# A hybrid decoder block on eight cores: token tiles cut by features and loaded between the retention's weights, and the MLP's clip moved to ScalarE

## The chip, the cores and the metric

The kernel runs on the 8 cores of one Trainium2 chip. Each core has its own engines: TensorE (PE: matmuls; PEld is its weight load), VectorE (DVE), ScalarE (ACT), GpSimd (POOL) and SyncE (SP), which issues the DMAs here. The metric is the device time of one execution in microseconds, that of the slowest core. Lower is better.

## What is computed

One layer of a hybrid decoder. 16 learned meta tokens are put ahead of 1,024 tokens of 1,024 features, so there are 1,040 rows.

```
u    = RMSNorm(h)
proj = u @ w_in                      # q, k, v of attention and retention, gates
h   += (sig(g_a) * P_a(DiffAttn(u)) + sig(g_r) * P_r(Retention(u))) @ w_out
u    = RMSNorm(h)
h   += square(relu(u @ w_up)) @ w_down
out  = RMSNorm(h)[:, 16:]
```

DiffAttn has 8 heads of two softmax maps each, with ALiBi distances, causal; its output is (p0 - lambda * p1) V. Retention has 4 heads with a decay in place of the softmax. The MLP is 4,096 wide. All is float32.

## The kernel before

Each core computes 128 query rows (16 of each block of 128) against all keys. No products with K or V are stored: the retention and attention take P U first (the probabilities times the normed tokens, in steps retU and daU), and the weights of V after (retV, daV). So the tokens themselves are operands of the sums over tokens. They stand in memory in eight tiles x 0 to x 7 of 128 x 1,024; x j holds the 128 tokens of block j with all their features. A sum retU d makes feature tile d (128 features) from columns d of all eight tiles and the meta tokens xm; daU d does the same for attention.

Float32 products are done in three passes of fp32r operands. Every tile of weights or tokens (128 x 1,024, 512 KB) is therefore split: ScalarE rounds the raw tile to a high part (w_hi, L919 by the helper `copy`), VectorE subtracts it for the low part (w_lo, L541), and TensorE multiplies high by high, low by high and high by low (L554 to L556). x 7, the last block, is not split: `last_block_pass` (L695) takes it as it is, in one matmul.

The order of all work is one list, PLAN, of 279 steps of TensorE. The part that the change touches reads, with K (h, q) a quarter of the keys of head h, S (h, c) the scores of head h's map c, T h the transposes of its combined map, gate (g, k) tile k of gate g:

```
... gate 2,0  S 5,0  gate 2,1  S 5,1  K 7,0..3  T 5  gate 2,2  S 6,0  gate 2,3  S 6,1  gate 2,4 .. 2,7
T 6  gate 3,0  S 7,0  gate 3,1  S 7,1  gate 3,2 .. 3,7  T 7
retU 0  retU 1  retV 0,0  retV 0,1  retU 2  retV 1,0  retV 1,1 ... retU 7 ...  retV 7,1
daU, daV, wr (retention's projection), wd (attention's), wo, then up and down of the MLP in four chunks
```

All engines run through PLAN in order. TensorE raises pe_step after each step; ScalarE and VectorE do what a step's result asks for when it has ended (`ended`). After S (h, c) VectorE adds the distances and takes the maximum (logits, L1246), ScalarE takes the exponential; after S (h, 1) VectorE also makes the low part of the next head's keys (ks, L1165, two instructions). It combines the two maps of head 6 at gate (2,5) and of head 7 at gate (3,4) (L1257 to L1265). After T h both copy their share into a_raw; S (h + 1, 0) waits for both. The rounding of the retention's probabilities (p_hi, p_lo) is at gates (3,3), (3,5) and (3,6). After retU d ScalarE makes pur_hi, VectorE pur_lo. At retU 3 ScalarE applies sigmoid and silu to the gates.

Loads are issued by SP in the order of STREAM: each tile when TensorE is about to use it for the first time by PLAN, and the token tiles after the gates that TOKENS_AFTER names. SP waits, tile by tile, until the step that last used the place has ended, then issues. The places of weights are a ring of 4 slots and some regions that are free for a while. Token tile j lies where the transposed tokens of feature tile j stood, whose last use is K (7, j // 2). In this part gate (2,3) takes the slot that K (6,3) frees, (2,4) that of gate (2,0), (2,5) that of gate (2,1), (2,6) that of K (7,3), (2,7) that of (2,2), (3,0) that of (2,3), (3,1) and (3,2) those of S (6,1), (3,3) that of (2,5), (3,7) that of (3,2); the tiles of the retention's V take, two by two, the slots freed by gates (3,3) to (3,6) and then those of the V tiles two pairs back.

When a tile is split is worked out ahead by `place_tiles`: it gives each step a cost in ns, each transfer 1,460 ns in a queue and 2,200 of latency (5,500 more for a token tile), and puts ScalarE's and VectorE's instruction at the step where the tile should have landed, at the latest SPLIT_NS (4,500) ahead of its first use for the high and LOW_NS (3,000) for the low part. For token tiles that first use was retU 0 for all.

In the MLP (`up` steps) VectorE clips half a chunk of 512 features out of PSUM at zero (L1397), waits for itself, and squares it (L1398); fT transposes it. ScalarE had no part in it but for one sum of squares after (up, 0, 7).

Of the kernel before, what the change touches and what calls it, by code (L numbers as in the profile page):

```python
# [32 lines left out]
P = 128  # L33
# [98 lines left out]
TOKENS_AFTER = {("gate", 2 + (n + 2) // KT, (n + 2) % KT): (n,) for n in range(BLOCKS)}  # L132
# [30 lines left out]
def is_plain(tile):  # L163

    return tile[0] == "daV" or tile == ("x", LAST_BLOCK)
# [24 lines left out]
def place_tiles(opens, closes, whole):  # L190
# [9 lines left out]
    for tile in STREAM:  # L200
        if tile[0] == "x":

            behind[tile] = STEP[("K", DA_HEADS - 1, tile[1] // 2)]
            latest, needed = ahead(STEP[("retU", 0)], SPLIT_NS), ahead(STEP[("retU", 0)], LOW_NS)
# [69 lines left out]
    "uT_hi": "ScalarE rounded it, transposed", "uT_lo": "its rest is there",  # L274
    "f_out": "VectorE squared half a chunk of hidden features", "fT_hi": "ScalarE rounded them, transposed",
# [5 lines left out]
def build(nc, t):  # L281
    ctx = ExitStack()
    with ctx:
# [84 lines left out]
        for k in range(KT):  # L368
# [3 lines left out]
            x_hi.append(at(f"x_hi{k}", o, [D], F32R))  # L372
            x_raw.append(at(f"x_raw{k}", o + PITCH, [D]))
            x_lo.append(at(f"x_lo{k}", o + PITCH, [D], F32R))
# [162 lines left out]
        def low_part(eng, engine, tile):  # L537

            hi, lo, raw = split(tile)
            eng.wait_ge(S["w_hi"], hi_count[tile])  # L540
            return engine.tensor_tensor(lo[:, :], raw[:, :], hi[:, :].bitcast(F32), ALU.subtract)  # L541
# [4 lines left out]
        def _(pe):  # L546
# [133 lines left out]
            def tokens_ready(j):  # L680
                if j == LAST_BLOCK:
                    pe.wait_ge(S[f"xt_in{j}"], 32)
                elif j < BLOCKS:
                    engine, count = low_count["x", j]
                    pe.wait_ge(S[f"lo_{engine}"], count)
                else:
                    pe.wait_ge(S["xm_lo"], 1)

            def tokens(j, d):
                cols = slice(d * P, (d + 1) * P)  # L690
                return x_hi[j][:, cols], x_lo[j][:, cols]

            def last_block_pass(out, d, probs):

                nc.tensor.matmul(out, x_raw[LAST_BLOCK][:, d * P:(d + 1) * P], probs, start=False, stop=False)  # L695
# [5 lines left out]
            def ret_sum(d):  # L701

                pe.wait_ge(S["pur_lo"], d - 1) if d >= 2 else pe.wait_ge(S["kf"], DA_HEADS)
                for j in KEYS:
                    if d == 0:
                        tokens_ready(j)
                        pe.wait_ge(S["p_lo"], (1, 1, 2, 2, 3, 3, 3, 3, 4)[j])
                    out = ret_met(psum[:, d % 2, :], j)
# [205 lines left out]
        def _(act):  # L914
# [6 lines left out]
            def high_part(tile):  # L921
# [5 lines left out]
                copy(hi[:, :], raw[:, :]).then_inc(S["w_hi"], 1)  # L927
# [56 lines left out]
            def run(step):  # L984
# [77 lines left out]
                elif step == ("up", 0, KT - 1):  # L1062
# [526 lines left out]
```

## Time and profile before

| | us |
|---|---|
| runs (3) | 607.22 median, 606.03 to 607.61 |
| the profiled execution | 606.49 |
| its span, slowest core (4) | 604.7 |
| spans of all cores | 598.4 to 604.7 |
| PE busy | 543.5 (90%) |
| DVE busy | 398.2 (66%) |
| ACT busy | 316.1 (52%) |
| DMA | 110.17 MB, mean 182 GB/s |

The span is from the first to the last instruction of a core; all rows below are of core 4. Busy time of PE counts matmuls whose ends are modelled, and PEclk is the mean clock granted to TensorE as a share of 2.4 GHz. An idle time is given with what ended it.

### The profile page before, as it was taken

To read this page: it belongs to the slowest core of one execution; us is meant where nothing else is said; L and a number is where in the kernel's file an instruction comes from. 1 tells how busy PE (TensorE), PEld (TensorE's weight loads), DVE (VectorE), ACT (ScalarE), POOL (GpSimd) and SP (SyncE) were. 2 spreads that over 40 slices of the span, in tenths; PEclk is the share of its full clock that TensorE was granted. 3 is DMA by queue.
4 is the path that set the end of the run, shared out by engine and by line. 5 is a ranking of instruction groups with operands and counts; after the bars stand their busy time and mean duration, and the time that the engine had idled before them with its cause. 6 is when DMAs were issued, how large, how long until landed. Compare 5 with 4: busy or idle time off the path is not lost.

```text
span 604.7 us, 6953 instructions; the slowest of 8 cores (598.4 to 604.7 us)
## 1 busy us (share of the span) xinstructions
PE 543.5 (90%) x2730; PEld 452.7 (75%) x2730; DVE 398.2 (66%) x528; ACT 316.1 (52%) x408; POOL 0.2 (0%) x4
## 2 busy tenths in 40 slices
PE   1997776999999999996979999999996979999994
PEld 1995554897888987894658888888895657777783
DVE  3997767213647765658898655431128979998995
ACT  4864576103634354427686955221126557866782
POOL 0000000000000000000000000000000000000000
PEclk9997989899899999999899999999998999999999
DMA  7955667104422133059652555222269999999991
GB/s 229 327 179 153 214 182 222 40 1 138 142 105 67 39 105 106 0 163 298 234 201 75 176 188 190 104 70 98 77 211 331 325 314 289 340 336 307 335 338 38
DMA packets 30385, 110.17 MB, mean 182 GB/s; under 512 B 3504, under 2 KB 3760, under 8 KB 30224
## 3 DMA queue, kind: packets, MB, share of 16 engines
q1 hardware_dynamic: 30352, 109.72, 55.3%
q8 instruction: 22, 0.36, 0.3%
q14 instruction: 11, 0.09, 0.1%
HBM read 109.19 MB, written 0.52 MB: 181 GB/s over the span
## 4 chain that ended last, share of the span: by engine, by line
PE 68%; DVE 17%; ACT 6%; DMA 4%; issue 3%; SPq 1%; DVEq 0%; ACTq 0%
PE psum L554 20%; PE psum L555 19%; PE psum L556 19%; DVE w_lo L541 8%; DMA w_raw<-in_w 3%; PE psum L670 2%; PE psum L669 2%; ACT w_hi L919 2%; PE psum L775 2%; DMA xt_raw<-in_xt 2%; PE psum L578 1%; DVE ks L1165 1%; PE psum L676 1%; PE psum L699 1%; ACT ks L919 1%
## 5 line engine op out<-in xcount | busy, mean ns | idle before, releaser
L541 DVE TENSOR_TENSOR w_lo<-w_raw,w_hi 128x1024 fp32r<-128x1024 f32 x176 | 207.7, 1220 | 36.4 <-ACT w_hi L919 35.0
L919 ACT ACTIVATE w_hi<-w_raw 128x1024 fp32r<-128x1024 f32 x176 | 179.0, 1055 | 49.0 <-DMA w_raw<-in_w 48.8
L554 PE MATMUL psum<-xt_hi,w_hi 128*128 128x348 f32 x192 | 63.0, 328 | 12.1 <-DVE xt_lo L1173 12.1
L555 PE MATMUL psum<-xt_lo,w_hi 128*128 128x348 f32 x192 | 62.2, 324 | 0.0
L556 PE MATMUL psum<-xt_hi,w_lo 128*128 128x348 f32 x192 | 62.1, 324 | 0.0
L554 PE MATMUL psum<-w_hi,xo_hi 128*128 128x512 f32 x96 | 43.3, 451 | 13.6 <-DVE w_lo L541 12.4
L554 PEld LDWEIGHTS psum<-xt_hi,w_hi 128*128 128x128 f32 x192 | 36.5, 190 | 13.7 <-issue 12.8
L1246 DVE CUSTOM_DVE_ANT_0 z<-psum,bias 128x1044 f32<-128x1044 f32 x16 | 19.9, 1245 | 31.7 <-PE psum L670 31.7
L555 PE MATMUL psum<-w_lo,xo_hi 128*128 128x512 f32 x96 | 40.0, 417 | 0.0
L556 PE MATMUL psum<-w_hi,xo_lo 128*128 128x512 f32 x96 | 39.9, 416 | 0.0
L1349 DVE TENSOR_SCALAR pud<-psum,vecs 128x512 f32<-128x512 f32 x8 | 6.0, 750 | 49.2 <-PE psum L699 49.2
L919 ACT ACTIVATE pud<-psum,vecs 128x512 f32<-128x512 f32 x8 | 5.5, 689 | 61.5 <-PE psum L699 61.5
L555 PEld LDWEIGHTS psum<-xt_lo,w_hi 128*128 128x128 f32 x192 | 36.5, 190 | 0.0
L556 PEld LDWEIGHTS psum<-xt_hi,w_lo 128*128 128x128 f32 x192 | 36.5, 190 | 0.0
L554 PEld LDWEIGHTS psum<-w_hi,xo_hi 128*128 128x128 f32 x96 | 19.5, 203 | 22.1 <-DVE w_lo L541 15.0
L981 ACT ACTIVATE z<-z,few 128x1044 f32<-128x1044 f32 x16 | 18.7, 1167 | 27.3 <-DVE few L1251 24.9
L554 PE MATMUL psum<-a_hi,x_hi 128*128 128x512 f32 (+2 forms) x88 | 31.7, 360 | 0.0
L556 PE MATMUL psum<-a_hi,x_lo 128*128 128x512 f32 (+2 forms) x88 | 31.3, 355 | 0.0
L555 PE MATMUL psum<-a_lo,x_hi 128*128 128x512 f32 (+2 forms) x88 | 31.2, 355 | 0.0
L919 ACT ACTIVATE a_raw<-psum,few 128x96 f32<-128x96 f32 (+3 forms) x40 | 10.3, 351 | 35.5 <-PE psum L676 35.5
L554 PE MATMUL psum<-w_hi,fT_hi 128*128 128x512 f32 x64 | 25.3, 396 | 2.1 <-DVE w_lo L541 2.1
L554 PE MATMUL psum<-w_hi,uT_hi 128*128 128x512 f32 x64 | 25.6, 400 | 1.8 <-DVE w_lo L541 1.2
(205 smaller groups left out, 1127.7 us busy)
## 6 DMA issues: line engine op xcount, KB each, us to landing
w_raw<-in_w SPq DMA_DIRECT2D x184, 512.0 KB, 7.4
xt_raw<-in_xt SPq DMA_DIRECT2D x8, 522.0 KB, 12.4
x_raw<-in_w SPq DMA_DIRECT2D x8, 512.0 KB, 11.2
decay<-in_decay SPq DMA_DIRECT2D x1, 1504.0 KB, 10.1
bias<-in_dist SPq DMA_DIRECT2D x1, 522.0 KB, 3.9
xo_raw<-in_xo SPq DMA_DIRECT2D x1, 512.0 KB, 17.5
x_res<-in_x_own SPq DMA_DIRECT2D x1, 512.0 KB, 5.9
g_fin<-in_g_fin SPq DMA_DIRECT2D x1, 512.0 KB, 10.8
```

The costliest lines, as they stand in the source:

```text
L541: return engine.tensor_tensor(lo[:, :], raw[:, :], hi[:, :].bitcast(F32), ALU.subtract)
L554: nc.tensor.matmul(out, st_hi, mv_hi, start=first, stop=False)
L555: nc.tensor.matmul(out, st_hi, mv_lo, start=False, stop=False)
L556: return nc.tensor.matmul(out, st_lo, mv_hi, start=False, stop=last)
L578: mm = nc.tensor.transpose(psum[:, bank, n * P:(n + 1) * P], src, ident[:, :])
L669: nc.tensor.matmul(out, q_hi[:, c, h, :], ks[h % 2][c][:, part], start=True, stop=False)
L670: mm = nc.tensor.matmul(out, q_lo[mine, h, :], ks[h % 2][c][mine, part], start=False, stop=True)
L676: mm = nc.tensor.transpose(psum[:, SCORE_BANKS[j // 4], (j % 4) * P:(j % 4 + 1) * P], z[:, 0, key_cols(j)], ident[:, :])
L775: mm = nc.tensor.matmul(psum[:, 4 + h // 4, (h % 4) * P:(h % 4 + 1) * P], pud[d % 2][:, h, :], w_raw[slot[tile]][:, h * P:(h + 1) * P], st ...
L919: return nc.scalar.activation(dst, src, func, scale=scale)
L981: nc.scalar.activation(z[:, c, 0:LQ], z[:, c, 0:LQ], ACT.Exp, bias=nb[:, c:c + 1], scale=DA_SCALE, accum_out=esum[:, c:c + 1]).then_inc(S[ ...
L1246: nc.vector.tensor_tensor_reduce(z[:, c, 0:LQ].rearrange("p (n k) -> p n k", n=3), psum[:, SCORE_BANKS[0]:SCORE_BANKS[0] + 3, 0:PART], bia ...
```

## The change

A token tile x d now holds feature tile d (128 features) of all 1,024 tokens, with the token index running over blocks along the columns. retU d and daU d use x d alone. The split covers the first 7 x 128 = 896 columns of each tile; the last 128, block 7, are used as they are. Eight tiles are split instead of seven. The loads of x 0, x 1 and x 2 follow gates (2,6), (3,3) and (3,7) in STREAM, and x 3 to x 7 follow retV (0,1) to retV (4,1). Each is planned against its own retU d.

In the MLP ScalarE, at the end of each (up, c, 7), clips both halves from PSUM to f_st; VectorE then computes max(PSUM, 0) * f_st in one instruction.

```diff
-TOKENS_AFTER = {("gate", 2 + (n + 2) // KT, (n + 2) % KT): (n,) for n in range(BLOCKS)}
+TOKENS_AFTER = {("gate", 2, 6): (0,), ("gate", 3, 3): (1,), ("gate", 3, 7): (2,),
+                **{("retV", d, 1): (d + 3,) for d in range(KT - 3)}}
 def is_plain(tile):
-    return tile[0] == "daV" or tile == ("x", LAST_BLOCK)
+    return tile[0] == "daV"
-            latest, needed = ahead(STEP[("retU", 0)], SPLIT_NS), ahead(STEP[("retU", 0)], LOW_NS)
+            latest, needed = ahead(STEP["retU", tile[1]], SPLIT_NS), ahead(STEP["retU", tile[1]], LOW_NS)
-            x_hi.append(at(f"x_hi{k}", o, [D], F32R))
+            x_hi.append(at(f"x_hi{k}", o, [LAST_BLOCK * P], F32R))
-            x_lo.append(at(f"x_lo{k}", o + PITCH, [D], F32R))
+            x_lo.append(at(f"x_lo{k}", o + PITCH, [LAST_BLOCK * P], F32R))
             def tokens(j, d):
-                cols = slice(d * P, (d + 1) * P)
-                return x_hi[j][:, cols], x_lo[j][:, cols]
+                rows = slice(j * P, (j + 1) * P)
+                return x_hi[d][:, rows], x_lo[d][:, rows]
             def last_block_pass(out, d, probs):
-                nc.tensor.matmul(out, x_raw[LAST_BLOCK][:, d * P:(d + 1) * P], probs, start=False, stop=False)
+                nc.tensor.matmul(out, x_raw[d][:, LAST_BLOCK * P:], probs, start=False, stop=False)
             def ret_sum(d):
                 pe.wait_ge(S["pur_lo"], d - 1) if d >= 2 else pe.wait_ge(S["kf"], DA_HEADS)
+                tokens_ready(d)
                 for j in KEYS:
                     if d == 0:
-                        tokens_ready(j)
                         pe.wait_ge(S["p_lo"], (1, 1, 2, 2, 3, 3, 3, 3, 4)[j])
+                        if j == BLOCKS:
+                            pe.wait_ge(S["xm_lo"], 1)
 # ScalarE
-                elif step == ("up", 0, KT - 1):
+                elif kind == "up":
+                    c = n[0]
+                    if c >= 2:
+                        ended("fT", c - 2, 1)
+                    for half in range(2):
+                        copy(f_st[c % 2][:, halves[half]], psum[:, up_banks(c)[half], :], func=ACT.Relu)\
+                            .then_inc(S["f_relu"], 1)
+                    if c:
+                        return
 # VectorE
-                    if c >= 2:
-                        ended("fT", c - 2, 1)
                     for half in range(2):
-                        link(nc.vector.tensor_scalar(dst, src, 0.0, None, ALU.max))
-                        nc.vector.tensor_tensor(dst, dst, dst, ALU.mult).then_inc(S["f_out"], 1)
+                        dve.wait_ge(S["f_relu"], 2 * c + half + 1)
+                        nc.vector.scalar_tensor_tensor(dst, src, 0.0, dst, ALU.max, ALU.mult).then_inc(S["f_out"], 1)
 # the host
-            return rows(x, n[0])
+            return x.reshape(BLOCKS, P, KT, P)[:, :, n[0], :].transpose(1, 0, 2).reshape(P, D)
```

## Rows read from the trace of the kernel before

**Rows 1.** Busy time by stage: stretch, length, each engine's busy time (instructions), PEclk, DMA share, GB/s.

```profile
262.00:316.00 54.00, 43.96 (x190) 32.59 (x189) 42.28 (x60) 35.65 (x50) 0.00 (x0) 0.94 0.77 251
316.00:372.00 56.00, 55.58 (x305) 48.98 (x304) 35.03 (x43) 38.51 (x53) 0.00 (x0) 1.00 0.48 159
372.00:441.00 69.00, 69.00 (x404) 60.92 (x402) 22.59 (x34) 14.75 (x20) 0.00 (x0) 1.00 0.24 85
...
506.00:591.00 85.00, 81.70 (x372) 66.48 (x371) 81.28 (x86) 62.20 (x67) 0.00 (x0) 1.00 0.97 325
```

**Rows 2.** Timeline of TensorE, 269 to 316 us: start, duration, instruction, idle before.

```profile
269.95 1.15 PE L676 MATMUL psum<-ident,z 128*128 128x128 f32 x9
...
273.61 0.39 PE L669 MATMUL psum<-ks,q_hi 128*128 128x348 f32 x1 [1.13 <-issue]
...
286.00 0.80 PE L554 MATMUL psum<-w_hi,xo_hi 128*128 128x512 f32 x1 [3.72 <-DVE w_lo L541]
...
291.28 1.15 PE L676 MATMUL psum<-ident,z 128*128 128x128 f32 x9
...
309.22 0.50 PE L554 MATMUL psum<-w_hi,xo_hi 128*128 128x512 f32 x1 [1.90 <-DVE w_lo L541]
...
315.31 0.47 PE L554 MATMUL psum<-p_hi,x_hi 128*128 128x512 f32 x1
```

**Rows 3.** SP's longest wait, 230 to 262 us: total, times, longest.

```profile
SPq L483 <- PE psum L556: 24.4, 1, 24.4
```

**Rows 4.** Timeline of VectorE, 270 to 290 us.

```profile
271.60 1.24 DVE L1228 TENSOR_TENSOR kf<-psum,rbc 128x1044 f32<-128x1044 f32 x1
...
282.19 2.50 DVE L1165 TENSOR_TENSOR ks<-kf,ks 64x1044 fp32r<-64x1044 f32 x2
...
288.70 1.31 DVE L1261 SCALAR_TENSOR_TENSOR z<-z,few 128x1044 f32<-128x1044 f32 x1
```

**Rows 5.** Timeline of ScalarE at 306 us.

```profile
306.68 1.99 ACT L919 ACTIVATE w_hi<-w_raw 128x1024 fp32r<-128x1024 f32 x2
```

**Rows 6.** Timeline of ScalarE at retU 3.

```profile
338.98 0.82 ACT L919 ACTIVATE a_hi<-a_raw 128x768 fp32r<-128x768 f32 x1
```

**Rows 7.** Timeline of VectorE at retU 3.

```profile
341.37 2.35 DVE L541 TENSOR_TENSOR w_lo<-w_raw,w_hi 128x1024 fp32r<-128x1024 f32 x2
```

**Rows 8.** Timeline of TensorE: the first matmul of retV (3,0).

```profile
342.75 0.45 PE L554 MATMUL psum<-w_hi,pur_hi 128*128 128x512 f32 x1
```

**Rows 9.** Weight loads, from issue to landing: issued at 506 to 600 us, then 316 to 372.

```profile
DMA to landing us min/median/max: 9.5/12.8/14.6
...
DMA to landing us min/median/max: 3.2/4.1/6.0
```

**Rows 10.** Instructions by line, 500 to 600 us: busy, mean ns, idle before.

```profile
L541 DVE TENSOR_TENSOR w_lo<-w_raw,w_hi 128x1024 fp32r<-128x1024 f32 x62 | 72.4, 1220 | 1.5 <-ACT w_hi L919 1.2
...
L1398 DVE TENSOR_TENSOR f_st<-f_st 128x512 f32<-128x512 f32 x8 | 5.5, 693 | 0.3
...
L1397 DVE TENSOR_SCALAR f_st<-psum 128x512 f32<-128x512 f32 x8 | 5.5, 685 | 0.2 <-PE psum L556 0.2
L919 ACT ACTIVATE fT_hi<-psum 128x512 fp32r<-128x512 f32 x8 | 4.7, 593 | 5.8 <-PE psum L578 5.8
...
L1411 DVE SCALAR_TENSOR_TENSOR h_own<-psum,few,h_own 128x512 f32<-128x512 f32 x2 | 1.5, 750 | 2.6 <-PE psum L556 2.6
```

**Rows 11.** Waits from 506 us on: us in total, times, longest.

```profile
PE psum L554 <- DVE w_lo L541: 3.3, 3, 1.6
...
ACT w_hi L919 <- DMA w_raw<-in_w: 14.3, 29, 1.5
```

**Rows 12.** Timeline of ScalarE: the last weight tile.

```profile
591.03 1.06 ACT L919 ACTIVATE w_hi<-w_raw 128x1024 fp32r<-128x1024 f32 x1 [0.30 <-DMA w_raw<-in_w]
```

**Rows 13.** Timeline of VectorE: the last five low parts, and the end of the last sum.

```profile
587.07 6.29 DVE L541 TENSOR_TENSOR w_lo<-w_raw,w_hi 128x1024 fp32r<-128x1024 f32 x5
...
596.66 0.75 DVE L1411 SCALAR_TENSOR_TENSOR h_own<-psum,few,h_own 128x512 f32<-128x512 f32 x1 [1.29 <-PE psum L556]
```

More of the change, by code:

```diff
@@ L274 @@
     "uT_hi": "ScalarE rounded it, transposed", "uT_lo": "its rest is there",
+    "f_relu": "ScalarE clipped half a chunk of hidden features at zero",
     "f_out": "VectorE squared half a chunk of hidden features", "fT_hi": "ScalarE rounded them, transposed",
@@ L540, in low_part @@
             eng.wait_ge(S["w_hi"], hi_count[tile])
-            return engine.tensor_tensor(lo[:, :], raw[:, :], hi[:, :].bitcast(F32), ALU.subtract)
+            return engine.tensor_tensor(lo[:, :], raw[:, 0:lo.shape[-1]], hi[:, :].bitcast(F32), ALU.subtract)
         @block.tensor
@@ L678, in turn_probs, with tokens_ready @@
                 return mm
[L680 to L687, printed above, removed]
+            def tokens_ready(d):
+                engine, count = low_count["x", d]
+                pe.wait_ge(S[f"lo_{engine}"], count)
             def tokens(j, d):
-                cols = slice(d * P, (d + 1) * P)
-                return x_hi[j][:, cols], x_lo[j][:, cols]
+                rows = slice(j * P, (j + 1) * P)
+                return x_hi[d][:, rows], x_lo[d][:, rows]
             def last_block_pass(out, d, probs):
-                nc.tensor.matmul(out, x_raw[LAST_BLOCK][:, d * P:(d + 1) * P], probs, start=False, stop=False)
+                nc.tensor.matmul(out, x_raw[d][:, LAST_BLOCK * P:], probs, start=False, stop=False)
             def meta_pass(out, d, probs):
@@ L926, in high_part @@
                     act.wait_ge(raw_in[slot[tile]], 16 * turn_of[tile])
-                copy(hi[:, :], raw[:, :]).then_inc(S["w_hi"], 1)
+                copy(hi[:, :], raw[:, 0:hi.shape[-1]]).then_inc(S["w_hi"], 1)
             def high_probs(hi, raw, j, cols):
@@ L1084, in reads @@
                                 "fT", "down half") or \
-                    (kind == "t" and n[1] == 1) or (kind == "gate" and n[1] == KT - 1) or \
-                    step in (("qr", KT - 1), ("qa", KT - 1), ("up", 0, KT - 1), ("retV", KT - 1, 1), ("daV", KT - 1))
+                    (kind == "t" and n[1] == 1) or (kind in ("gate", "up") and n[1] == KT - 1) or \
+                    step in (("qr", KT - 1), ("qa", KT - 1), ("retV", KT - 1, 1), ("daV", KT - 1))
             waiting = iter(splits)
```

## The prediction, made before the change was timed

> **What bounds the kernel now.** I read three views in this order: busy time by stage, the waits of TensorE inside each stage, and the order of work on the engines that it waits for. The table by stage [rows 1] shows three kinds of stretch. From 316 to 441 us TensorE is busy all the time (55.58 of 56, then 69.00 of 69), with DMA at a share of 0.48 and 0.24: TensorE sets the pace. From 506 to 591 us TensorE, VectorE (81.28 of 85) and DMA (share 0.97) are all full. The stretch with room is 262 to 316 us: TensorE is busy 43.96 of 54 us and was granted 0.94 of its clock, while VectorE has 42.28 us of work.
>
> That stretch is the end of the score phase: T 5 (first transpose at 269.95), the 14 gate steps from (2,2) to (3,7), S 6, S 7, T 6, T 7, then retU 0 at 315.31, which is 45.36 us later [rows 2]. TensorE's long pause ends at 286.00: 3.72 us for the low part of gate (2,6). Then come further ones, of which the 1.90 us at 309.22, gate (3,5), is the largest. After the long pause TensorE ran at the 1.2 GHz level of its two: the two gate steps from 286.00 to T 6 at 291.28 took 5.3 us [rows 2], 2.4 more than two steps of 1.4 us (six matmuls 0.23 apart).
>
> Why are the gates late? SP issues in order, and token tile 0 stands ahead of gate (2,3) in STREAM. SP waited 24.4 us for step K (7,0) before the first x load [rows 3]; the slots of gates (2,3), (2,4), (2,5) had been free long before, since their predecessors end with K (6,3) and gates (2,0), (2,1). Then eight token tiles share the DMA with the gates, while ScalarE and VectorE must also split seven token tiles (1.22 us each on VectorE) among the gates.
>
> **The new order, part 1: the loads.** The stage now asks for x 0, 1 and 2 only; gates (2,3) to (2,5) are issued when their slots are free, some 20 us earlier, under the K steps where DMA is idle. By the planner's rule their splits come at K (7,0) to K (7,2). I walk VectorE and ScalarE in program order from there, with durations from the rows, the steps' order from PLAN, 1.4 us for a gate step, 2.05 for an S step and 0.95 for a T step.
>
> *T 5 to S (6,0).* VectorE no longer starts a weight's low part at K (7,3), so kf follows K (7,3) at once, not at 271.60 [rows 4]. S (6,0) then waits only for ScalarE's copies: 272.5 instead of 273.61, 1.1 us gained.
>
> *Gate (2,6).* It is issued as K (7,3) ends, as before, but has only x 0 beside it, so it is there long before use. S (6,0), gate (2,3) and S (6,1) end at 278.2. VectorE then has logits 1.35 us, the low keys of head 7 (two of 1.25, the 2.50 us row [rows 4]) and the low part 1.22: 283.3. TensorE has ended gate (2,5) at 281.0 and waits 2.3 us, not 3.7. So this wait does not vanish: the low keys take the place of the late load. Gain so far 286.0 - 283.3 = 2.7 us.
>
> *Gates (3,0) to (3,2).* Low part of (2,7) to 284.4, then the combination of head 6, which ran from 288.13 to 290.0 (its last part is the row at 288.70 [rows 4]), now to 286.3; bias 0.7, the low part of (3,0) to 288.1. TensorE runs two gates and T 6 to 287.4 and starts (3,0) at 288.15, before 293.16: 5.0 gained. S (7,0) waits for ScalarE's gate copies, a high part and its share of T 6, to 289.8; gate (3,2) starts at 295.6, 5.3 gained.
>
> *Gates (3,4) to retU 0.* One low part of a token tile is left between logits (7,0) and (7,1) where there were two, and none ahead of (3,4) and (3,5). (3,4) can start at 299.2. ScalarE rounds (3,5) at 299.3 right behind the last exponential, where x 5 stood ahead of the pair of high parts that began at 306.68 [rows 5]; its low part ends at 301.5, gate (3,5) starts at 301.55 instead of 309.22: 7.7 gained. From there both runs have the same chain (p's first part, low part of (3,7), head 7's combination, T 7); retU 0 starts at 307.7, 7.6 us earlier. TensorE's remaining waits sum to about 5 us.
>
> *The clock.* The walk takes the full clock. I do not know whether a wait of 2.3 us brings on the lower level as the 3.7 us one did; the ends are 0 and 2.4 us [rows 2], and I take 1.2. The Trainium skill ("TensorE: Matmul & The Clock Gate", "What's actually happening") says that the low clock is the default and that activity releases it. By that rule alone a shorter wait is not exempt, and the full 2.4 us would stay; by the row at 309.22, after whose 1.90 us wait the clock stayed up on this core, nothing would. The result of the stage: 7.6 - 1.2 = 6.4 us gained, between 5.2 and 7.6.
>
> **Part 2: x 2 to x 7 among the retention's weights.** Bytes and work are the same: eight tiles split over 896 columns are seven over 1,024. Each transfer has a deadline of its own, retU d. In this stretch a weight lands a median of 4.1 us after issue and 6.0 at most [rows 9]; x 7 is issued behind retV (4,1), at 339 us by the old clock, and its split is due about 350: hidden. Each x adds 0.85 us on ScalarE and 1.0 on VectorE per 6.5 us of TensorE's work. VectorE had 35.03 of 56 us [rows 1], so five or six more fit, except at one place. ScalarE's rounding of a key tile at retU 3 is queued behind two table loads, two sigmoids and a silu and starts only at 338.98 [rows 6], so it comes late to pur_hi 3. With x 3 and x 4 ahead of that it comes 0.8 later still. The low part of retV (3,0) ended at 342.59 (the pair of 2.35 us from 341.37 [rows 7]) and TensorE took it at 342.75 [rows 8]: no slack. It now ends at 343.4, and x 5 stands between it and the low part of retV (3,1), which ends at 345.4 where TensorE would ask at 344.85. Cost 0.5 + 0.6 = 1.1 us. The ends: 0, if the order shifts favourably, and 2.2, if x 6 and x 7 do it once more each.
>
> **Part 3: the clip on ScalarE.** Per half chunk VectorE did 685 + 693 ns, and the new single instruction is of the kind of L1411 at 750 ns [rows 10]: 0.63 us less each, eight times, 5.0 us of VectorE's time. ScalarE gets eight copies of 593 ns (fT_hi's shape [rows 10]), 4.7 us; it is busy 62.20 of 85. It also waits now for the end of (up, c, 7); behind it are queued the high parts of the tiles three steps on, (down, 3) for c = 1. What hides that is VectorE's backlog: ahead of 62 low parts it stood idle 1.2 us in all for a high part [rows 10]. If that cover were gone it would cost 1.2 us (two copies) a chunk.
>
> What is this worth at the end? TensorE waits 3.3 us in all from 506 us on, ScalarE waits 14.3 us in 29 places for DMA [rows 11], and a weight lands 12.8 us after issue (median) [rows 9]: SP is some eight tiles ahead and DMA is what is full. The last tile lands at 591.0, is rounded at 591.03, and the low part ends at 587.07 + 6.29 = 593.36 [rows 12, 13]. The last chunks need four more groups of three matmuls, 0.7 us each: 596.2. VectorE's last sum started at 596.66, so only 0.5 us lies between this chain and the real one. VectorE's saved 5 us gives 0 to 0.5 us; I take 0. The Trainium skill ("HBM Reference", the opening table and text) gives a core about 358 GB/s when both of a pair stream; the 325 GB/s here [rows 1] agrees that DMA is close to its limit, and at 358 the stretch's 54 tiles would take 79 us instead of 85.
>
> **Sum.** -7.6 + 1.2 + 1.1 + 0 = -5.3 us. It is carried to the end: from 372 to 441 us TensorE runs without a wait and DMA is at 0.24, so the last stages start earlier by the same amount. The profiled execution took 606.49 (span 604.7, 1.8 around it), 0.7 under the median 607.22 of the runs; 606.5 - 5.3 = 601.2, and from the median 601.9. I say 601.4.
>
> **Rivals.** *VectorE, not DMA, is the bound of the MLP.* For it: it is busy 81.28 of 85 us. Against: the landing chain above. It would return TensorE's 3.3 us: 598.1. Chance 0.13. *The stage gains little, since VectorE's and ScalarE's queues are what bound it.* 42.28 us of VectorE's work, less 6.4 for the token tiles that leave and 3.7 for the three gates, is 32.2, in a stage that I make 38 us long; if each of the two S steps and T 7 met one more low part of 1.22 us the gain is about 2: 604.5. Chance 0.12. *The change moves nothing measurable:* the stage's gain is paid back in full at the retention, if ScalarE's late pur_hi holds up each of six retU by 1 us: 607. Chance 0.05. *Slower:* ScalarE's wait at (up, c, 7) starves VectorE. It needs the queue ahead of DMA to run empty, that is a hold of over 12.8 us in one chunk or 2 us on each of four not made up. It turns the total slower only beyond 5.3 + 1.8 us; at 2 us a chunk more than that (3.5 each) it would give 610. Against it stand the covers above. Chance 0.08. My forecast, a gain of 3.5 to 7.5 us, has 0.62.
>
> The range for 8 in 10: 597.5 takes in the first rival, 605 the second. What the measurement tells from no change is about 0.3%, 1.8 us. Faster: 0.62 + 0.13 + 0.12 = 0.87; same 0.05; slower 0.08.
>
> **What would show it.** SP issues three gates before K (7,0) ends. From T 5's first transpose to retU 0 there are 38 to 40 us, with the largest wait, 2 to 2.5 us, before gate (2,6), behind the low keys. TensorE waits about 1 us around retV (3,0) and (3,1). From the last landing to the end nothing changes (13.7 us), VectorE has some 5 us less work in the MLP and waits instead. I am wrong if the last landing comes earlier by much more than retU 0 does, if TensorE waits for x_lo, or if ScalarE's idle time ahead of the clip grows into TensorE's.

## The result, and the profile after

The changed kernel takes 602.1 us (median of 14 runs), the kernel before beside it 606.56 (14 runs). The ratio is 0.9926, with an interval from 0.9907 to 0.9945: faster by 0.7%, 4.5 us. Executions in which the cores of one die ran at a lower clock than the others are left out of every ratio below, except four in which only half of a die, or a part of both dies, did (some cores at a granted clock of 0.92 to 0.93: 614.88 us of the kernel with the clip alone, 620.16 and 621.15 us of the one with the order alone, 615.58 us of the one with three edits), so that these three ratios are too high; in the profiled executions that are used it came ahead of T 5 only. The profiled execution took 601.28 us; its slowest core is core 1, and in the changed kernel L541, L554 to L556, L676 and L1165 of before are L543, L556 to L558, L678 and L1173.

I measured the same seven stretches on all 8 cores of both profiles (us, mean of the cores):

| stretch | before | after | difference |
|---|---|---|---|
| start to T 5's first transpose | 267.94 | 267.19 | -0.75 |
| to retU 0 | 44.87 | 39.32 | -5.55 |
| to daU 0 (the retention) | 52.99 | 55.01 | +2.02 |
| to the issue of the last daV tile | 72.85 | 72.61 | -0.24 |
| to the landing of tile (up, 1, 2) | 63.64 | 63.44 | -0.20 |
| to the last landing | 85.39 | 85.76 | +0.37 |
| to the end | 14.07 | 13.51 | -0.56 |
| all | 601.75 | 596.83 | -4.92 |

The gain arises between T 5 and retU 0, and over a third of it is lost in the retention. The rest is nearly level; the 0.75 us ahead of T 5 is no part of the change (*Not foreseen*, below).

The same stages of core 1 of the changed kernel, which answer to [rows 1] (stretch, length, busy time of PE, PEld, DVE, ACT and POOL with their instructions, PEclk, DMA share, GB/s):

```profile
262.00:306.30 44.30, 38.50 (x170) 27.64 (x169) 33.40 (x50) 26.11 (x40) 0.00 (x0) 1.00 0.69 189
306.30:362.00 55.70, 54.04 (x292) 46.68 (x291) 41.30 (x47) 41.38 (x53) 0.00 (x0) 1.00 0.68 203
362.00:434.40 72.40, 72.40 (x420) 64.12 (x419) 22.92 (x36) 18.06 (x28) 0.00 (x0) 1.00 0.33 98
...
500.00:585.90 85.90, 84.52 (x380) 67.63 (x379) 76.75 (x80) 66.09 (x75) 0.00 (x0) 1.00 0.98 325
```

VectorE's work up to retU 0 fell from 42.28 to 33.40 us and rose behind it from 35.03 to 41.30. In the retention TensorE is no longer busy throughout (54.04 of 55.70). In the MLP VectorE is at 76.75 of 85.90 where it was at 81.28 of 85, and the DMA is as full as before.

The timeline of TensorE on core 1, T 5 to retU 0, answers to [rows 2] (start, duration, instruction, idle before):

```profile
267.48 1.14 PE L678 MATMUL psum<-ident,z 128*128 128x128 f32 x9
...
270.01 0.43 PE L671 MATMUL psum<-ks,q_hi 128*128 128x348 f32 x1
...
281.06 0.50 PE L556 MATMUL psum<-w_hi,xo_hi 128*128 128x512 f32 x1 [2.35 <-DVE w_lo L543]
...
285.95 0.47 PE L556 MATMUL psum<-w_hi,xo_hi 128*128 128x512 f32 x1 [0.76 <-DVE w_lo L543]
...
293.42 0.50 PE L556 MATMUL psum<-w_hi,xo_hi 128*128 128x512 f32 x1
...
299.47 0.50 PE L556 MATMUL psum<-w_hi,xo_hi 128*128 128x512 f32 x1 [0.77 <-DVE w_lo L543]
...
303.59 0.50 PE L556 MATMUL psum<-w_hi,xo_hi 128*128 128x512 f32 x1 [1.10 <-DVE w_lo L543]
...
306.34 0.48 PE L556 MATMUL psum<-p_hi,x_hi 128*128 128x512 f32 x1
```

These rows are T 5, S (6,0), gates (2,6), (3,0), (3,2), (3,5), (3,7) and retU 0. Count each from T 5 in both traces: retU 0 comes 38.86 us after T 5 where it came 45.36 after.

SP no longer holds three gates back behind the first token tile. It issues gates (2,3), (2,4) and (2,5) from 247.91 on [rows 3 had SP waiting then], 8 to 12 us earlier than before when counted from T 5; the prediction had "some 20 us". SP's timeline of core 1 (start, duration, issue):

```profile
247.91 6.48 SPq L491 DMA_DIRECT2D w_raw<-in_w  x3
```

What TensorE waits for at gate (2,6) is seen in VectorE's timeline: logits (6,1), the low keys of head 7, then the low part, in one row with that of (2,7):

```profile
275.78 1.25 DVE L1254 CUSTOM_DVE_ANT_0 z<-psum,bias 128x1044 f32<-128x1044 f32 x1 [2.10 <-PE psum L672]
...
277.25 2.49 DVE L1173 TENSOR_TENSOR ks<-kf,ks 64x1044 fp32r<-64x1044 f32 x2
279.78 2.36 DVE L543 TENSOR_TENSOR w_lo<-w_raw,w_hi 128x1024 fp32r<-128x1024 f32 x2
```

The loss in the retention, TensorE's timeline on core 1 at retV (3,0) and retV (3,1); before, [rows 8] had no wait at the first:

```profile
334.65 0.47 PE L556 MATMUL psum<-w_hi,pur_hi 128*128 128x512 f32 x1 [0.56 <-DVE w_lo L543]
...
336.69 0.50 PE L556 MATMUL psum<-w_hi,pur_hi 128*128 128x512 f32 x1 [0.42 <-DVE w_lo L543]
```

and VectorE's there, with x 5's low part between the two weights' [rows 7 had them back to back]:

```profile
333.29 1.21 DVE L543 TENSOR_TENSOR w_lo<-w_raw,w_hi 128x1024 fp32r<-128x1024 f32 x1
334.42 1.08 DVE L543 TENSOR_TENSOR x_lo<-x_raw,x_hi 128x896 fp32r<-128x896 f32 x1
335.42 1.22 DVE L543 TENSOR_TENSOR w_lo<-w_raw,w_hi 128x1024 fp32r<-128x1024 f32 x1
```

In the MLP the groups by line of core 1, 500 to 600 us, answer to [rows 10] (busy, mean ns, idle before):

```profile
L543 DVE TENSOR_TENSOR w_lo<-w_raw,w_hi 128x1024 fp32r<-128x1024 f32 x59 | 69.6, 1220 | 6.5 <-ACT w_hi L919 6.1
...
L1404 DVE SCALAR_TENSOR_TENSOR f_st<-psum,f_st 128x512 f32<-128x512 f32 x8 | 5.1, 683 | 0.9 <-ACT f_st L919 0.9
...
L919 ACT ACTIVATE f_st<-psum 128x512 f32<-128x512 f32 x8 | 4.3, 594 | 2.9 <-PE psum L558 2.9
```

and the waits of the same stretch answer to [rows 11]:

```profile
ACT w_hi L919 <- DMA w_raw<-in_w: 13.1, 23, 1.6
DVE w_lo L543 <- ACT w_hi L919: 6.1, 12, 1.1
...
PE psum L556 <- DVE w_lo L543: 1.4, 4, 0.5
```

The clip saves VectorE 685 + 693 - 683 = 695 ns eight times, 5.6 us. What it saves it now waits: 6.1 us for the high part, which waits 13.1 us for DMA.

### The profile page after: what moved, and what is told of

Its sections match the earlier page's. It is cut to its first block, busy times and chain, and to the rows that moved or that the text cites. A ratio compares the mean times of both kernels' runs of the same rounds, so it can differ in the third digit from the quotient of the medians.

```text
span 599.5 us, 6959 instructions; the slowest of 8 cores (593.4 to 599.5 us)
## 1 busy us (share of the span) xinstructions
PE 543.1 (91%) x2730; PEld 450.5 (75%) x2730; DVE 393.3 (66%) x521; ACT 319.0 (53%) x417; POOL 0.2 (0%) x4
## 4 chain that ended last, share of the span: by engine, by line
PE 66%; DVE 14%; DMA 10%; ACT 5%; issue 3%; SPq 1%; DVEq 0%; ACTq 0%
PE psum L556 19%; PE psum L558 18%; PE psum L557 18%; DMA w_raw<-in_w 9%; DVE w_lo L543 7%; PE psum L672 3%; PE psum L671 3%; ACT w_hi L919 2%; PE psum L775 2%; DMA xt_raw<-in_xt 1%; DVE ks L1173 1%; PE psum L580 1%; PE psum L678 1%; PE psum L697 1%; ACT ks L919 1%
## 5 line engine op out<-in xcount | busy, mean ns | idle before, releaser
L543 DVE TENSOR_TENSOR w_lo<-w_raw,w_hi 128x1024 fp32r<-128x1024 f32 x176 | 208.8, 1220 | 39.9 <-ACT w_hi L919 38.4
L556 PE MATMUL psum<-xt_hi,w_hi 128*128 128x348 f32 x192 | 63.7, 332 | 11.0 <-DVE xt_lo L1181 11.0
L558 PE MATMUL psum<-xt_hi,w_lo 128*128 128x348 f32 x192 | 62.7, 327 | 0.0
L556 PE MATMUL psum<-w_hi,xo_hi 128*128 128x512 f32 x96 | 41.9, 437 | 11.6 <-DVE w_lo L543 10.3
L556 PEld LDWEIGHTS psum<-xt_hi,w_hi 128*128 128x128 f32 x192 | 37.0, 193 | 12.6 <-issue 11.9
L558 PE MATMUL psum<-w_hi,xo_lo 128*128 128x512 f32 x96 | 39.2, 408 | 0.0
L557 PE MATMUL psum<-w_lo,xo_hi 128*128 128x512 f32 x96 | 38.8, 404 | 0.0
L558 PEld LDWEIGHTS psum<-xt_hi,w_lo 128*128 128x128 f32 x192 | 36.9, 192 | 0.0
L556 PEld LDWEIGHTS psum<-w_hi,xo_hi 128*128 128x128 f32 x96 | 18.9, 196 | 19.7 <-DVE w_lo L543 12.7
L556 PE MATMUL psum<-a_hi,x_hi 128*128 128x512 f32 (+2 forms) x88 | 31.7, 360 | 0.0
L558 PE MATMUL psum<-a_hi,x_lo 128*128 128x512 f32 (+2 forms) x88 | 31.1, 354 | 0.0
L556 PE MATMUL psum<-w_hi,fT_hi 128*128 128x512 f32 x64 | 26.1, 408 | 1.4 <-DVE w_lo L543 1.0
L556 PE MATMUL psum<-t_hi,xt_hi 128*128 128x256 f32 (+4 forms) x72 | 24.8, 344 | 2.1 <-DVE t_lo L1173 2.1
```

What stands on the lines that cost most here:

```text
L543: return engine.tensor_tensor(lo[:, :], raw[:, 0:lo.shape[-1]], hi[:, :].bitcast(F32), ALU.subtract)
L556: nc.tensor.matmul(out, st_hi, mv_hi, start=first, stop=False)
L557: nc.tensor.matmul(out, st_hi, mv_lo, start=False, stop=False)
L558: return nc.tensor.matmul(out, st_lo, mv_hi, start=False, stop=last)
```

## The experiments

Each stretch below is the mean of all eight cores of one profiled execution, as in the table above, and "the stage" is the one from T 5 to retU 0. In the changed kernel it is 39.32 us from T 5 to retU 0 and 55.01 us for the retention.

**The two halves of the change.** The loads alone:

```diff
-                        dve.wait_ge(S["f_relu"], 2 * c + half + 1)
-                        nc.vector.scalar_tensor_tensor(dst, src, 0.0, dst, ALU.max, ALU.mult).then_inc(S["f_out"], 1)
+                        link(nc.vector.tensor_scalar(dst, src, 0.0, None, ALU.max))
+                        nc.vector.tensor_tensor(dst, dst, dst, ALU.mult).then_inc(S["f_out"], 1)
...
```

> The change without its MLP part: token tiles by features, loaded among the retention's weights, VectorE clips and squares as before. Theory (all of the gain comes from the loads, the MLP is held by DMA and TensorE together): the ratio to the kernel before is that of the whole change, 0.991 to 0.994, from the first transpose of T 5 to retU 0 some 39.3 us against 44.9 before (means of the cores). Rival (VectorE is the MLP's bound, so the clip brings its share): this kernel gains 2 us or less, ratio 0.997 to 0.999.

Measured: ratio 0.992, interval 0.9881 to 0.9959. The stage took 40.16 us and the retention 54.86. The stage is 0.8 us longer than in the changed kernel; five cores fell to the 1.2 GHz level in it where two did there, and the three that kept the full clock took 38.05 to 39.73 us, as there (38.05 to 39.77). The ratio is that of the whole change, within its interval.

The clip alone is the reverse edit, made to the kernel before.

> The MLP part alone on the kernel before: ScalarE clips, VectorE squares in one instruction. Theory: 0 to 0.5 us less, ratio 0.999 to 1.000. From the last landing to the end 13.5 us on every core, where it was 13.5 to 15.3. Rival (VectorE bound): TensorE's waits of 3.3 us go, ratio 0.994 to 0.996.

Measured: ratio 1.0028 (0.9935 to 1.0121); without the run of 614.88 us the mean of the other three (606.13) is 0.9987 of that of the kernel before. The stage took 44.88, the retention 52.91, the stretch to the last landing 85.28. Only the end is shorter: 13.49 where it was 14.07, 13.45 to 13.51 on all eight cores where it was 13.5 to 15.3. The other pair agrees: the end takes 14.2 us with the loads alone and 13.51 in the changed kernel. So the clip is worth about 0.5 us, at the very end, by these stretches; the ratio is too wide to show it. The gain of the stage and the loss of the retention come from the loads.

**The order of the loads without the new cut of the tiles.** All eight token tiles stay as before, but are asked for later:

```diff
-TOKENS_AFTER = {("gate", 2 + (n + 2) // KT, (n + 2) % KT): (n,) for n in range(BLOCKS)}
+TOKENS_AFTER = {("gate", 2, 6): (0,), **{("gate", 3, n - 1): (n,) for n in range(1, BLOCKS)}}
```

> Token tiles by blocks as in the kernel before, seven of them split and all due at retU 0; only their loads are moved: x 0 behind gate (2,6), x 1 to x 7 behind gates (3,0) to (3,6). So the three gates go out early as in the change, but no split leaves the stage. Theory A (splits count as much as the order of loads, since VectorE sets the pace of the stage): T 5 to retU 0 takes 42 to 45 us, four token splits (4.9 us of VectorE) come together just ahead of retU 0 and TensorE waits there; ratio 0.996 to 1.001. Theory B (only SP's blocked queue made the stage slow): 39 to 40 us as in the change, ratio 0.991 to 0.993.

Measured: ratio 1.019 (1.0066 to 1.0314) from three runs, 612.79, 620.16 and 621.15 us, slower. The first, the only one of them that is not named above, is 1.0% above the kernel before (606.9), and the stretches of the profile agree with it, for they add up to 4.3 us, 0.7%: the stage takes 43.39 us, 1.5 less than before, but the retention 58.77, 5.8 more. Theory A was right on the stage and missed the total, since it had no loss in the retention. There TensorE's timeline (core 2 of this kernel) shows a wait of 2.84 us inside retU 0, which began at 310.07, and one of 1.70 us before retV (0,1):

```profile
302.39 0.55 PE L554 MATMUL psum<-w_hi,xo_hi 128*128 128x512 f32 x1 [1.90 <-DVE w_lo L541]
...
315.41 0.35 PE L554 MATMUL psum<-p_hi,x_hi 128*128 128x256 f32 x1 [2.84 <-DVE p_lo L1165]
...
325.78 0.47 PE L554 MATMUL psum<-w_hi,pur_hi 128*128 128x512 f32 x1 [1.70 <-DVE w_lo L541]
```

and VectorE's timeline of that core shows what stood ahead of the first:

```profile
308.97 0.89 DVE L1165 TENSOR_TENSOR p_lo<-p_raw,p_hi 128x704 fp32r<-128x704 f32 x1
309.77 4.62 DVE L541 TENSOR_TENSOR x_lo<-x_raw,x_hi 128x1024 fp32r<-128x1024 f32 x4
314.31 0.95 DVE L1165 TENSOR_TENSOR p_lo<-p_raw,p_hi 128x768 fp32r<-128x768 f32 x1
```

Four token splits pile up in front of the probabilities. Cutting by tokens makes every tile needed at retU 0; so the 1.5 us that the earlier gates gain is more than lost behind it. The cut by features is what gives five of the splits later deadlines.

**The silu apart from the sigmoids.** To test the cause of the retention's loss, the second half of ScalarE's block is moved two sums on:

```diff
                     for branch in (gate_a, gate_r):
                         copy(branch[:, :], branch[:, :], func=ACT.Sigmoid)
-                    copy(gate_out[:, :, :], gate_out[:, :, :], func=ACT.Silu).then_inc(S["sig"], 1)
+                if step == ("retU", 5):
+                    copy(gate_out[:, :, :], gate_out[:, :, :], func=ACT.Silu).then_inc(S["sig"], 1)
```

> The whole change, but the silu of the gates is moved from retU 3 to retU 5, so that ScalarE's block of 6.4 us at retU 3 is cut in two of about 3.3. Theory (ScalarE's block makes pur_hi and the weights' high parts late, and with x 5 in the row TensorE waits at retV (3,0) and (3,1)): both waits go, retU 0 to daU 0 takes 53.3 to 53.6 us against 55.0 in the change, total 1.5 us less than the change. Rival (the 2 us of this stretch come from TensorE's own slower steps or from late loads): no difference.

Measured: ratio 0.9915 (0.9874 to 0.9955), which can't be told from that of the changed kernel; the stretch can. The retention takes 53.26 us, 1.75 less (53.10 to 53.31 over the cores against 54.78 to 55.77), and is back within 0.3 of before; the stage took 39.89. TensorE's waits at retV 3 are gone. These are all the waits between 325 and 350 us on core 4 of this kernel (total, times, longest):

```profile
DVE a_lo L1174 <- ACT a_hi L919: 4.8, 2, 2.6
ACT pur_hi L919 <- PE psum L697: 4.4, 2, 2.9
DVE pur_lo L1182 <- ACT pur_hi L919: 1.0, 2, 0.6
```

The cause is shown: ScalarE's block at retU 3, with a token split behind it.

**The low part of gate (2,6) before the low keys.**

```diff
             low_at[tile] = at[tile]
+            if tile == ("gate", 2, 6):
+                continue
```

> The whole change, but VectorE makes the low part of gate (2,6) ahead of the logits of S (6,1) instead of behind the low keys of head 7. Theory (VectorE's row of work up to head 6's combination sets T 6, the order inside it doesn't matter): the wait of 2.3 us before gate (2,6) goes, but waits of the same sum appear at gate (2,7) or T 6, and T 5 to retU 0 stays at 38 to 39 us on cores whose clock stays up. Rival (the wait at gate (2,6) is itself the cost): 2 us less.

Measured: one run, 602.16 us, and no interval. The wait does not go: it stands one step later, before gate (2,7), and is 2.33 to 2.35 us on all cores. So what is put behind is late next, as the theory had it. The stage took 40.64 us. On the three cores where gate (3,7) was in time it took 38.8 to 39.0 us, against 38.05 to 38.2 on two such cores of the changed kernel; but these three fell to the 1.2 GHz level after the wait and those two did not, so what the order by itself is worth stays open.

**The low keys of head 7 later, at T 6.**

```diff
-                    if n[1] and 2 <= n[0] + 1 < DA_HEADS:
+                    if n[1] and 2 <= n[0] + 1 < DA_HEADS - 1:
                         low_keys(n[0] + 1)
+                if step == ("T", DA_HEADS - 2):
+                    low_keys(DA_HEADS - 1)
...
```

> The whole change, but the low keys of head 7 (2.5 us of VectorE) are made at T 6, behind head 6's combination and the low part of gate (3,0), instead of right after the logits of S (6,1). Theory (they stand ahead of what TensorE asks for first and are themselves needed only at S (7,0)): the wait at gate (2,6) goes, T 6 starts some 2 us earlier, S (7,0) waits for them instead; T 5 to retU 0 falls by 0.5 to 1.5 us. Rival (VectorE's total sets the stage): no difference, 38 to 39 us.

Measured: one run, 604.74 us; stage 42.86 us, 3.5 more. In these 3.5 us is also the clock: all eight cores fell to the 1.2 GHz level in the stage, where two did in the changed kernel. Both theories missed, since neither looked at SP. It waits for these keys before it issues a weight into a place beside them. SP's waits, 262 to 300 us, on core 4, first of this kernel:

```profile
SPq L490 <- DVE ks L1173: 10.9, 1, 10.9
```

then of the changed kernel:

```profile
SPq L490 <- DVE ks L1173: 3.7, 1, 3.7
```

The tile it holds up is gate (3,2), and all behind it; ScalarE's timeline of this kernel has the consequence:

```profile
289.10 1.06 ACT L919 ACTIVATE w_hi<-w_raw 128x1024 fp32r<-128x1024 f32 x1 [3.88 <-DMA w_raw<-in_w]
```

**The low keys earlier.** If late keys cost, early ones should pay: those of head 7 are made after S (6,0) instead of S (6,1).

```diff
-                    if n[1] and 2 <= n[0] + 1 < DA_HEADS:
+                    if 2 <= n[0] + 1 < DA_HEADS and n[1] == (n[0] < DA_HEADS - 2):
                         low_keys(n[0] + 1)
```

> The whole change, but VectorE makes the low keys of head 7 right after the logits of S (6,0), where it stands idle 2.1 us, instead of after those of S (6,1). By the run with the keys later, SP waits for these keys before it may load gate (3,2), and everything behind it. Theory (the keys' place matters twice, in VectorE's row and in SP's queue): gate (3,2) is issued some 4 us earlier, the wait before gate (2,6) goes, T 6 starts 0.9 us earlier; T 5 to retU 0 falls from 38.1 to 38.9 us to about 37 on cores whose clock stays up. Rival (only the sum of VectorE's work counts, as the run with the low part first showed): no difference.

Measured: ratio 0.9906 (0.9874 to 0.9939), which can't be told from that of the changed kernel. The stage is 38.18 us, 1.1 less; on the cores whose clock stayed up 37.0 to 39.1 (seven cores) against 38.05 to 39.8 (six), and on the four of them where gate (3,7) landed within 4.8 us 37.0 to 37.4. SP's 3.7 us wait is gone, and TensorE's longest wait is 0.8 us where the DMA is in time.

**Each token tile one place later.**

```diff
-TOKENS_AFTER = {("gate", 2, 6): (0,), ("gate", 3, 3): (1,), ("gate", 3, 7): (2,),
-                **{("retV", d, 1): (d + 3,) for d in range(KT - 3)}}
+TOKENS_AFTER = {("gate", 2, 6): (0,), ("gate", 3, 3): (1,),
+                **{("retV", d, 1): (d + 2,) for d in range(KT - 2)}}
```

> The whole change, but x 2 is loaded behind retV (0,1) instead of right behind gate (3,7), and x 3 to x 7 behind retV (1,1) to (5,1). Theory (in the change gate (3,7) lands 5.0 to 6.8 us after issue, against 4.4 before, because x 2 and the tiles behind it share the DMA, and ScalarE waits for it): it lands within 4.5 to 5.5 us, and T 5 to retU 0 is shorter by 0.5 to 1 us in the mean of the cores. Rival: no difference in the stage, since retV (0,0) is issued just as soon and shares the DMA too.

Measured: ratio 1.0072 (1.0052 to 1.0092), slower. The stage is unchanged (39.65), as the rival had it: gate (3,7) lands 4.1 to 6.2 us after its issue, 4.2 to 6.8 in the changed kernel. The retention takes 63.51, 8.5 more. TensorE's timeline of core 4 of this kernel, at retU 4, and the clock after it:

```profile
336.52 0.77 PE L556 MATMUL psum<-p_hi,x_hi 128*128 128x512 f32 x1 [3.90 <-DVE x_lo L543]
```

```profile
336.50:340.00 3.50, 3.48 (x9) 3.08 (x10) 3.02 (x3) 1.26 (x2) 0.00 (x0) 0.50 0.30 114
```

x 4's split is queued behind the sigmoid and silu block (ScalarE rounds it at 334.20, the block ends at 332.9), and the wait of 3.9 us brings the 1.2 GHz level. So the issue points of the change are one place from a loss of 8 us.

**Silu apart, token tiles later and keys late together.** The edits of the three kernels above, as one.

> The silu at retU 5, the low keys of head 7 at T 6 and the token tiles one place later, together on the whole change. If each gives what its theory says: 1.75 us at the retention, 1 us by the keys, 0.5 us by the loads, so some 3 us less than the change and 7 to 8 less than the kernel before, ratio 0.987 to 0.989. If only the silu counts: 1.7 us less than the change, ratio 0.990.

Measured: ratio 1.0044 (0.9996 to 1.0092), 1.0023 without the run of 615.58 us, far from the 0.987 to 0.989 of the expectation; stage 43.02, retention 58.51. The late keys cost the stage what they cost alone (42.86). The silu apart returns 5.0 of the 8.5 us that the later tiles lose, more than the 1.75 it returns alone.

**What is full in the MLP?** The up and down tiles are loaded at half size, with the clip on ScalarE and without. Both splits read the loaded half twice, so that the work of ScalarE, VectorE and TensorE is as in the full kernel; the other half of the MLP's weights is left out of the computation.

```diff
+                if tile[0] in ("up", "down"):
+                    sp.dma_start(w_raw[n][:, D // 2:], t["w"][TILE[tile]][:, 0:D // 2]).then_inc(raw_in[n], 16)
+                    return
...
+                    copy(hi[:, :].rearrange("p (a n) -> p a n", a=2), twice(raw)).then_inc(S["w_hi"], 1)
+                return engine.tensor_tensor(two(lo[:, :]), twice(raw), two(hi[:, :].bitcast(F32)), ALU.subtract)
...
```

> The whole change, but each MLP weight tile is loaded as its first 512 columns alone (half the bytes), and ScalarE and VectorE read that half twice, so that their work and TensorE's stay; the second half of each MLP weight tile is left out of the computation. It measures what DMA costs the MLP. Theory (DMA is full, but TensorE is nearly so too: 3.3 us of waits before, 1.6 in the change): from 65 us after daV 7's issue to the last low part the time falls by 1 to 3 us, no more. Rival (DMA is the only bound): it falls by 10 us or more, until TensorE waits for nothing.

> The same half loads of the MLP weight tiles, with VectorE clipping and squaring as in the kernel before (again the second half of each MLP weight tile is left out). Against the run with the clip on ScalarE it shows what VectorE's saved 5 us are worth once DMA no longer covers them. Theory (DMA and TensorE together held the gain down to 0.5 us): 1 to 3 us more than with the clip on ScalarE. Rival (VectorE's time never mattered, its backlog is only ahead of TensorE's need): the same time within 0.5 us.

From the issue of the last daV tile to the end (us, mean of the cores; the full loads are the kernel with the loads alone and the changed kernel):

| | full loads | half loads |
|---|---|---|
| without the clip on ScalarE | 162.50 | 162.67 |
| with it | 162.71 | 159.00 |

The kernel before and the one with the clip alone, which have full loads too, took 163.10 and 162.46, so that some 0.6 us is spread between kernels.
The ratios are 0.9878 (0.986 to 0.9896) with the clip and 0.9948 (0.9925 to 0.9971) without. VectorE's waits for its low parts, by line, 500 to 600 us, tell why. With half loads and the clip on VectorE (core 2 of that kernel) it stands idle for them 0.7 us in all:

```profile
L551 DVE TENSOR_TENSOR w_lo<-w_raw,w_hi 128x1024 fp32r<-128x1024 f32 x60 | 69.3, 1219 | 0.8 <-ACT w_hi L928 0.7
```

and stays the bound. With the clip on ScalarE (core 0 of that kernel) it stands idle little more, but has 5 us less to do:

```profile
L552 DVE TENSOR_TENSOR w_lo<-w_raw,w_hi 128x1024 fp32r<-128x1024 f32 x62 | 71.6, 1219 | 2.0 <-ACT w_hi L929 1.8
```

The busy times from 500 to 570 us, first with the clip on VectorE (core 2), then on ScalarE (core 0; columns as in [rows 1]), show the next bound:

```profile
500.00:570.00 70.00, 66.76 (x304) 54.10 (x303) 67.21 (x73) 47.94 (x57) 0.00 (x0) 1.00 0.65 183
...
500.00:570.00 70.00, 69.58 (x318) 56.86 (x317) 65.26 (x70) 54.79 (x68) 0.00 (x0) 1.00 0.66 193
```

DMA and VectorE are bounds of nearly equal length here. Easing either alone gives nothing or at most 0.5 us, both together 3.5 (162.50 - 159.00), and then TensorE is busy 69.58 of 70 us. Both expectations had the right side and 1 to 3 us; the step between the two half-load kernels is 3.7.

**The better version.** Early keys and the silu apart together:

> The keys early and the silu at retU 5 together on the whole change: 1.75 us less at the retention (retU 0 to daU 0 in 53.3) and 1 to 1.5 us less from T 5 to retU 0. Against the kernel before a ratio of 0.987 to 0.989, against the change 2.7 to 3.2 us less.

Measured: ratio 0.9882 (0.9865 to 0.99), median 600.66 us, which beats both kernels: its interval lies below that of the changed kernel (0.9907 to 0.9945). The stage takes 38.31, the retention 53.21, all 593.92 us in the mean of the cores, 2.9 less than the changed kernel. TensorE's waits on core 0, 262 to 305 us:

```profile
PE psum L556 <- DVE w_lo L543: 3.5, 6, 0.8
```

The change's own waits were 5.5 us there. What is left on cores 1, 2, 4 and 6 is gate (3,7), late by DMA (below).

## Why the prediction was right, and where it was off

The forecast was a gain of 5.3 us; the mean over the cores fell by 4.9 and the median by 4.5. The likeliest case was the one that came, and the places were right, but the closeness of the sum is partly luck. The two terms that the forecast was made of, 6.4 gained in the stage and 1.1 lost in the retention, came out at 5.55 and 2.02, which makes 3.5 and not 5.3. The other 1.4 us lie in stretches for which it had nothing, above all 0.56 at the end, which is the clip, and 0.75 ahead of T 5, which is spread.

*The stage, part 1.* I can set the walk against core 1, which had the full clock as the walk has. Gained against before, counted from T 5: S (6,0) 1.1 (walked 1.1); gate (2,6) 2.5 (2.7); (3,0) 4.7 (5.0); (3,2) 5.0 (5.3); (3,5) 7.3 (7.7). The wait of 2.35 us before (2,6), behind the low keys, is where the walk put it, at 2.3. Then retU 0: 6.5, where 7.6 was walked. The step that failed is "from there both runs have the same chain". Gate (3,7) is no longer in time. It can be issued only when gate (3,2) has ended, and the waits that TensorE had between the two are shorter now, so TensorE asks for it 6.3 us after its issue on core 1 where it asked 7.5 us after on core 4 before. It lands 5.0 us after its issue there and 4.2 to 6.8 over the cores, and before it landed after 4.2 to 6.7; so the load is hardly slower (5.2 us in the mean against 4.9), it has less time. ScalarE on core 1:

```profile
301.21 1.06 ACT L919 ACTIVATE w_hi<-w_raw 128x1024 fp32r<-128x1024 f32 x1 [1.22 <-DMA w_raw<-in_w]
```

On core 2 the same row reads:

```profile
304.00 1.06 ACT L919 ACTIVATE w_hi<-w_raw 128x1024 fp32r<-128x1024 f32 x1 [2.97 <-DMA w_raw<-in_w]
```

and TensorE waits 2.85 us and runs into retU 0 at the low clock. On cores 3 and 7, where the tile landed after 4.4 and 4.2 us, the wait before gate (3,7) is 0.3 to 0.5 us, as on core 4 before, and the gain is 7.2 to 7.3 us counted from that core. The text expected of the kernel with the token tiles one place later blames x 2 for the late gate, and compares with the 4.4 us of core 4 alone. With x 2 issued two tiles further back the stage stayed at 39.65 us and the tile landed after 4.9 us in the mean, so x 2 is not the cause of more than a small part. That the shorter time costs the rest is read from the rows; no run gave the gate its time back.

*The clock.* The term was 1.2 us, between 0 and 2.4. After the 2.3 us wait one core of eight fell to the low level in the changed kernel. That was a favourable draw: the same wait stands in five more of the kernels here, and over all six 20 of 48 cores fell. A fall costs about 1.5 us and not 2.4: with the token tiles one place later, cores 0, 4 and 6 fell and took 39.4 to 39.7 us for the stage, core 3 did not and took 38.04, all with gate (3,7) in time. The row at 309.22, after whose wait of 1.90 us the clock stayed up, was that of core 4; on five of the eight cores the clock did fall there (PEclk 0.50 from 307 to 310 us on core 2). So part of the gain is that fewer cores run at the low level, two falls in the stage where there were 13. The mean gain of the stage over the cores was 5.55, in the range of 5.2 to 7.6 and below the 6.4 I took. Of the missing 0.9, 0.5 is the point of departure: the walk begins from core 4, whose stage took 45.36 us where the mean was 44.87. The rest is the late gate and the clock.

*The retention, part 2.* The place was right: retV (3,0) and (3,1), behind the sigmoid and silu block. The size was not. I summed 1.1 us (0.65 and 0.55 by my own figures, so 1.2) and it was 2.0; the rows' idle times, 0.56 and 0.42, sum to what I walked, but from start to start the two stretches took 1.5 us longer, and each retU besides 0.03 to 0.05. Moving the silu takes out 1.75 and so settles the cause for most of it.

*The clip, part 3.* "0 to 0.5, I take 0": it is 0.5, at the end, by the stretches of two pairs of kernels. The hold of ScalarE at (up, c, 7) cost nothing that shows, and the slower rival is out. The first rival (VectorE alone is the bound, 598.1) is out too: the clip alone frees VectorE and gives 0.5 us. Half the loads alone free the DMA and give nothing. My argument against it, that DMA alone is full, was only half of the truth: were DMA it alone, half loads without the clip would have gained. The Trainium skill ("Perfetto Trace Analysis", "Identifying the Most-Contended Engine") says to find the engine of highest occupancy (for DMA the use of the HBM bandwidth) and to optimise it first. In the kernel before VectorE (81.28 of 85) and TensorE (81.70 of 85) stand at 0.96 and the DMA share at 0.97 [rows 1]. Whichever of VectorE and DMA the rule picks, the kernels that ease that one alone gain at most 0.5 us.

*Not foreseen.* T 5 comes 0.75 us earlier, where I had counted none; T 5 varies over the cores from 265.2 to 268.5 in the changed kernel and from 266.4 to 270.0 before. The kernels built on the changed one, which do nothing else ahead of T 5, have means of 267.0 to 268.7 (seven of them, the changed one with them), on both sides of the 267.94 of before. So it is spread.

## What to carry to other kernels

Give a transfer its own deadline before moving it: a later issue made the kernel about 1% slower while all tiles were needed at one step, and the kernel became faster once the cut let five of them wait. When waits go from a stage, look for the loads whose issue hangs on a step of that stage: they lose the same time for landing. Look also at what long block stands before the splits of the moved loads. Where two resources are full together, ease both or neither, and test it by halving one.

## What the runs showed of the hardware

- **The clock.** Waits of 3.7 to 3.9 us before gate (2,6) were followed by the 1.2 GHz level on all 7 cores that had one in the kernel before (core 7 waited 2.6 us there); waits of 2.3 us before the same gate on 20 of 48, in six kernels (one of eight in the changed kernel, four in the one with the silu apart, five in the one with the loads alone). In the one with the silu apart the four that fell took 39.6 to 42.4 us for the stage, the others 38.0 to 40.0. The Trainium skill ("TensorE: Matmul & The Clock Gate", "What's actually happening") says that activity releases the throttle; the wait's length alone did not decide here. In TensorE's timeline of core 5 of the changed kernel the level falls 1.5 us after the wait has ended:

```profile
279.81 0.50 PE L556 MATMUL psum<-w_hi,xo_hi 128*128 128x512 f32 x1 [2.34 <-DVE w_lo L543]
...
281.37 0.63 PE L556 MATMUL psum<-w_hi,xo_hi 128*128 128x512 f32 x1
...
285.49 0.50 PE L556 MATMUL psum<-w_hi,xo_hi 128*128 128x512 f32 x1
```

- **A table load** of ScalarE takes 1.28 us here and the function starts at once: the load at 324.46 is followed by the sigmoid at 325.76. The Trainium skill ("ScalarE: Activation LUTs", "What ACT_TABLE_LOAD costs") puts a switch at about 2.66 us with a drain; the rows of the changed kernel, core 1, do not have the drain, and they decide:

```profile
322.45 1.99 ACT L919 ACTIVATE w_hi<-w_raw 128x1024 fp32r<-128x1024 f32 x2
324.46 1.28 ACT L919 ACT_TABLE_LOAD   x1
325.76 1.06 ACT L919 ACTIVATE gate_a<-gate_a 128x1024 f32<-128x1024 f32 x1
```

- **Idle time ahead of a matmul** understates a short stall: 0.98 us of it stood for 1.5 us from start to start, since the modelled ends of matmuls lie up to 0.2 us behind the next start.
- **The same load lands at different times on different cores.** Gate (3,7), 512 KB, landed 4.3 to 4.4 us after its issue on cores 0, 3, 5 and 7 of the kernel with early keys and the silu apart, and 5.8 to 6.2 us after on cores 1, 2, 4 and 6, with the same tiles issued behind it. Between kernels the mean moved little: 4.9 us before, 5.2 in the changed kernel. What makes it late on some cores is not shown.
